# VectorE compares and ScalarE sums the long tiles of a top-k search; the recurrence's masks and small weights are loaded earlier

**Profile.** The page is one execution under the profiler, slowest core; times in us unless marked ns, Lnnn a source line. Parts: engine busy times, 40 slices in busy tenths (PEclk is TensorE's granted clock), DMA queues, the critical chain, the costliest instruction groups (busy, mean ns, idle before and its releaser), DMA issues. The chain is left out here.

```text
span 3905.6 us, 52043 instructions
## 1 busy us (share of the span) xinstructions
PE 3524.5 (90%) x22038; PEld 2771.5 (71%) x22038; DVE 1805.8 (46%) x2956; ACT 824.0 (21%) x1460; POOL 338.8 (9%) x277
## 2 busy tenths in 40 slices
PE   6989667887889899999997698899999999999998
PEld 3757455675667688888886576686667788887877
DVE  2259887443335622223452454432226544444556
ACT  2141122322332500000122143200003311111112
POOL 0000155652000100000000000000000000000000
PEclk8999778998999899999998898999999999999999
DMA  6145400110012311112231000111114111113434
GB/s 198 53 56 172 156 34 18 35 56 12 12 39 75 113 54 49 49 49 81 97 124 56 33 1 22 38 38 33 49 60 145 60 48 49 49 44 113 140 108 146
DMA packets 217112, 270.25 MB, mean 69 GB/s; under 512 B 11084, under 2 KB 177266, under 8 KB 216627
## 3 DMA queue, kind: packets, MB, share of 16 engines
q1 hardware_dynamic: 211595, 247.87, 19.8%
q10 hardware_dynamic: 3192, 11.17, 1.6%
q0 software_dynamic: 2096, 7.87, 0.5%
HBM read 232.80 MB, written 34.08 MB: 68 GB/s over the span
## 5 line engine op out<-in xcount | busy, mean ns | idle before, releaser
L1880 PE MATMUL psum<-hT_hi,wcut_lo 128*128 128x512 f32 x1856 | 591.9, 396 | 30.3 <-DVE hT_lo L1919 17.1
L1882 PE MATMUL psum<-hT_hi,wcut_hi 128*128 128x512 f32 x1856 | 584.4, 392 | 0.0
L1884 PE MATMUL psum<-hT_lo,wcut_hi 128*128 128x512 f32 x1856 | 584.0, 392 | 0.0
L1880 PEld LDWEIGHTS psum<-hT_hi,wcut_lo 128*128 128x128 f32 x1856 | 351.9, 190 | 110.8 <-issue 20.6
L1882 PEld LDWEIGHTS psum<-hT_hi,wcut_hi 128*128 128x128 f32 x1856 | 351.9, 190 | 73.5
L1884 PEld LDWEIGHTS psum<-hT_lo,wcut_hi 128*128 128x128 f32 x1856 | 351.5, 189 | 73.8
L1862 DVE CAST wcut_hi<-raw 128x1024 fp32r<-128x1024 f32 x256 | 177.1, 692 | 488.9 <-PE psum L1884 463.0
L1880 PE MATMUL psum<-wcut_hi,xcut_lo 128*128 128x512 f32 x1120 | 347.8, 392 | 19.0 <-DVE xcut_lo L1998 13.8
L1882 PE MATMUL psum<-wcut_hi,xcut_hi 128*128 128x512 f32 x1120 | 347.1, 391 | 0.0
L1884 PE MATMUL psum<-wcut_lo,xcut_hi 128*128 128x512 f32 x1120 | 346.7, 391 | 0.0
L994 POOL TENSOR_TENSOR st<-st,nhalf 128x1 f32<-128x1 f32 (+1 forms) x77 | 61.7, 809 | 3085.6 <-DVE st L670 3085.6
(11 more groups left out here) (427 smaller groups left out, 4619.7 us busy)
## 6 DMA issues: line engine op xcount, KB each, us to landing
raw<-in_w_ffn_down SPq DMA_DIRECT2D x88, 512.0 KB, 3.5
raw<-in_w_ffn_up SPq DMA_DIRECT2D x66, 512.0 KB, 3.8
slot<-in_ada_w SPq DMA_DIRECT2D x24, 1024.0 KB, 11.2
raw<-in_w_in SPq DMA_DIRECT2D x28, 512.0 KB, 5.4
raw<-in_w_ffn_gate SPq DMA_DIRECT2D x22, 512.0 KB, 3.8
slot<-in_w_in SPq DMA_DIRECT2D x10, 1024.0 KB, 6.5
raw<-in_w_out SPq DMA_DIRECT2D x16, 512.0 KB, 3.6
x_one<-xrow SPq DMA_DIRECT2D x16, 512.0 KB, 2.7
```

Source lines behind the costliest of these rows:

```text
L1880: pe.matmul(outs[i], al, bs[i][0], start=start, stop=False, skip_group_check=True)
L1882: pe.matmul(outs[i], ah, bs[i][0], start=False, stop=False, skip_group_check=True)
L1884: mm = pe.matmul(outs[i], ah, bs[i][1], start=False, stop=stop, skip_group_check=True)
```

**Timings so far.**

| | us |
|---|---|
| median of three runs | 3908.62 (3900.99 to 3909.49) |
| profiled execution, its time | 3907.02 |
| its span | 3905.6 |
| first and last count (line 789) | 284.8 to 577.7 |

**Task.**

```python
topk = min(TOPK_MAX, T // 4)                       # 256
score = jnp.einsum('bth,bths->bts', wi, jax.nn.relu(jnp.einsum('bthd,bsd->bths', qi, ik)))
score = jnp.where(causal[None], score, -jnp.inf)
_, sel = lax.top_k(score, topk)
...
def step(S, inp):                                  # the recurrence, 8 heads of 64 x 64
    r_t, w_t, k_t, v_t, a_t, b_t = inp
    sa = jnp.einsum('bhij,bhj->bhi', S, a_t)
    S = S * w_t[:, :, None, :] + sa[..., None] * b_t[:, :, None, :] + v_t[..., None] * k_t[:, :, None, :]
    return S, jnp.einsum('bhij,bhj->bhi', S, r_t)
```

**Change tried.** The search walks the tiles from the longest to the shortest. For the three long ones (widths 1024, 896, 768) DVE writes only the 0/1 comparison, and ACT sums it, in a generator of its own (`best_sums`) that is drawn in step with DVE's; the three short ones are counted on DVE as before. The count is compared with a wanted count for each column instead of being started at an offset, which adds one small DVE operation in the passes over the exponent. Four yields, not three, are drawn beside each weight step. The write of the latents, and the loads of masks and small weights (with a semaphore `mk` of their own), are issued after the load of weight block 3, behind the last score; the buffers are moved so that this is free of conflicts.

```diff
--- before.py
+++ after.py
@@ -221,7 +221,7 @@
             K.D[n] = Signal(nc, f"landed_{n}")
 
     dma("misc", "rows", "gb", "x0", "x1", "x2", "m2", "prows", "st0", "st1", "spill", "rb", "raw", "prev", "attw", "bias", "hot",
-        "toep0", "toep1", "pos", "wo0", "wo1", "grow", "pp")
+        "toep0", "toep1", "mk", "pos", "wo0", "wo1", "grow", "pp")
     dma(*[f"w{i}" for i in range(NSLOT)], *[f"r{i}" for i in range(4)], *[f"xs{i}" for i in range(4)], *[f"xo{i}" for i in range(4)])
     K.slots = [region(i * SLOT, (i + 1) * SLOT).take("slot", SLOT) for i in range(NSLOT)]
     K.raws = [region(i * 1024, (i + 1) * 1024).take("raw", 1024) for i in range(4)]
@@ -277,7 +277,8 @@
     K.ikT, K.att, K.iw = r.take("ikT", 1024), r.take("att", 8, 456), r.take("iw", 8, 8)
     K.kvB, K.ikB, K.zrow = r.take("kvB", 128), r.take("ikB", 64), r.take("zrow", 12)
     K.oh = r.take("oh", 1152)
-    r = region(M0 + 4096, M0 + 6144)
+    r = region(M0 + 4096, HI0)
+    K.counts = [r.take("counted", 512, dt=BF) for _ in range(3)]
     K.over, K.tied, K.rank = r.take("over", 512, dt=BF), r.take("tied", 512, dt=BF), r.take("rank", 1024)
     K.maskb = region(HI0, HI0 + 2112).take("maskb", 2112, dt=BF)
     K.top = region(W1 - 48, W1).take("top", 8, 6)
@@ -287,10 +288,7 @@
     lo, ph, spare, mlow = region(W0, M0), region(K.P3, W1 - 48), region(0, NSLOT * SLOT), region(M0, M0 + 4096)
     K.muB, K.mx, K.prev, K.rowB = lo.take("muB", 1536), lo.take("mx", 1024), lo.take("prev", 1536), lo.take("rowB", 7, 512)
     MASKS = offs["inv"][0] - offs["cum"][0]
-    K.wlo, K.wg0, K.wg1, K.mk = ph.take("wlo", 512), ph.take("wg", 512), ph.take("wg", 512), ph.take("mk", MASKS)
-    K.front_at = ph.at + -ph.at % 8
     K.sig, K.aa, K.Pi, K.kk, K.Pm, K.tmp = [ph.take(n, 512) for n in ("sig", "aa", "Pi", "kk", "Pm", "tmp")]
-    K.Pes = [ph.take("Pe", 512) for _ in range(3)]
 
     def five(reg, name, n):
         return [reg.take(name, 2, 512).rearrange("p a (w q n) -> p a w q n", w=2, q=4) for _ in range(n)]
@@ -298,8 +296,12 @@
     def heads(reg, name, n):
         return [reg.take(name, 2, 4, 64) for _ in range(n)]
 
+    K.T1 = heads(ph, "T1", 2)
+    assert ph.at == K.P3 + 4096
+    K.wlo, K.wg0, K.wg1, K.mk = ph.take("wlo", 512), ph.take("wg", 512), ph.take("wg", 512), ph.take("mk", MASKS)
+    K.Pes = [ph.take("Pe", 512) for _ in range(3)]
     K.MK, K.XX, K.RR = five(ph, "MK", 2), five(ph, "XX", 2), five(ph, "RR", 3)
-    K.TX, K.T1, K.LV = heads(ph, "TX", 2), heads(ph, "T1", 2), heads(spare, "LV", 2)
+    K.TX, K.LV = heads(ph, "TX", 2), heads(spare, "LV", 2)
     K.PCs, K.sm, K.bon = ph.take("PC", 4, 8), ph.take("sm", 6, 8), ph.take("bon", 5, 8)
     K.aT, K.bT, K.kT = [spare.take(n, 4, 128) for n in ("aT", "bT", "kT")]
     K.rT = [spare.take("rT", 4, 128) for _ in range(3)]
@@ -323,12 +325,10 @@
     r, last = region(HI0 + 4224, W1), region(4 * SLOT, 5 * SLOT)
     K.qa = [r.take("qa", 1024) for _ in range(2)]
     K.qT1 = r.take("qTa", 1024)
+    assert r.at == K.P3
+    K.Mh = [r.take("Mh", 1024) for _ in range(2)]
     K.Lg = [r.take("Lg", 1024) for _ in range(2)]
     K.idbf, K.s1 = r.take("idbf", 64, dt=BF), r.take("sa", 4, 8)
-    assert r.at <= K.front_at
-    r.skip(K.front_at - r.at)
-    K.Mh = [r.take("Mh", 1024) for _ in range(2)]
-    assert r.at <= K.front_at + 6 * 512
     K.ya = r.take("ya", 8, 512)
     e = region(r.at, r.at + 2304)
     r.skip(2304)
@@ -443,6 +443,8 @@
     sp.dma_start(K.oh[0:33, :], I["c_hot"]).then_inc(*D["hot"].up("hot", 16))
     for key in ROW_LOADS:
         ring_load(sp, K, key, *row_weight(K, key))
+        if key == ("rkv", 3):
+            rwkv_weights(sp, K)
         if key == ROW_LOADS[-1]:
             rwkv_constants(sp, K)
 
@@ -758,7 +760,7 @@
         score_vector(v, K, t, 2 * q + 1)
     K.best = best_rows(v, K)
     for i in range(ROWS_FIRST, len(ROW_STEPS) + 1):
-        for _ in range(3 if ROW_STEPS[i - 1][0] == "rkv" else 2):
+        for _ in range(passes_beside(i)):
             next(K.best)
         if ROW_STEPS[i - 1][0] == "mod":
             mod_vector(v, K, ROW_STEPS[i - 1], ROW_BANK[i - 1])
@@ -767,6 +769,10 @@
     v.tensor_copy(K.AB[:, 3, :], K.modc[:, 24:32]).then_inc(*V.up())
 
 
+def passes_beside(i):
+    return 4 if ROW_STEPS[i - 1][0] == "rkv" else 2
+
+
 
 
 
@@ -777,55 +783,82 @@
     return K.scores[:, MOFF[t]:MOFF[t] + (t + 1) * 128]
 
 
-def count_rows(v, K, candidates, start):
-
-    V = K.V
-    for i, t in enumerate(TILES):
-        out = (K.over, K.tied)[i % 2][:, 0:(t + 1) * 128]
-        if i >= 2:
-            v.wait_ge(*V.at(("counted", i - 2)))
+def counted_by(K, t):
+
+    return K.S if t >= 5 else K.V
+
+
+def count_rows(v, K, n, candidates):
+
+    V, S = K.V, K.S
+    for t in TILES[::-1]:
+        i, W = t - 2, (t + 1) * 128
+        a, c = score_tile(K, t), candidates(i)
+        if counted_by(K, t) is S:
+            if t == NT - 1:
+                v.wait_ge(*V.own())
+            v.tensor_scalar(K.counts[t - 5][:, 0:W], a, c, None, ALU.is_ge).then_inc(*V.up(("compared", n, t)))
         else:
-            v.wait_ge(*V.own())
-        v.tensor_scalar(out, score_tile(K, t), candidates(i), start(i), ALU.is_ge, ADD, accum_out=K.top[:, 0, i:i + 1]).then_inc(
-            *V.up(("counted", i)))
+            if t == 2:
+                v.wait_ge(*V.at(("counted", n, 4)))
+            v.tensor_scalar((K.over, K.tied)[t % 2][:, 0:W], a, c, 0.0, ALU.is_ge, ADD, accum_out=K.top[:, 0, i:i + 1]).then_inc(
+                *V.up(("counted", n, t)))
         yield
+    v.wait_ge(*S.at(("counted", n, 5)))
     v.wait_ge(*V.own())
+
+
+def best_sums(s, K):
+
+    for n in range(33):
+        for t in TILES[::-1]:
+            if counted_by(K, t) is K.S:
+                a = K.counts[t - 5][:, 0:(t + 1) * 128]
+                s.wait_ge(*K.V.at(("compared", n, t)))
+                s.activation(a, a, ACT.Copy, accum_out=K.top[:, 0, t - 2:t - 1]).then_inc(*K.S.up(("counted", n, t)))
+            yield
+        if n == 0:
+            yield
 
 
 def best_rows(v, K):
     V, G = K.V, K.G
-    count, sign, first, power_, part, cand, tmp, over = [K.top[:, i, :] for i in range(8)]
+    count, sign, wanted, power_, part, cand, tmp, over = [K.top[:, i, :] for i in range(8)]
     column = lambda a: lambda i: a[:, i:i + 1]
     for t in TILES:
         v.wait_ge(*G.at(("masked", t)))
-    yield from count_rows(v, K, lambda i: 0.0, lambda i: 0.0)
+    yield from count_rows(v, K, 0, lambda i: 0.0)
     v.tensor_scalar(tmp, count, float(TOP), None, ALU.is_lt).then_inc(*V.up())
     v.wait_ge(*V.own())
     v.tensor_scalar(sign, tmp, -2.0, 1.0, MUL, ADD).then_inc(*V.up())
     for i, t in enumerate(TILES):
-        v.tensor_scalar(first[:, i:i + 1], tmp[:, i:i + 1], float(2 * TOP - 1 - (t + 1) * 128), None, MUL).then_inc(*V.up())
+        v.tensor_scalar(wanted[:, i:i + 1], tmp[:, i:i + 1], float((t + 1) * 128 + 1 - 2 * TOP), float(TOP), MUL, ADD).then_inc(*V.up())
     v.wait_ge(*V.own())
     for i, t in enumerate(TILES):
         a = score_tile(K, t)
         v.tensor_scalar(a, a, sign[:, i:i + 1], None, MUL).then_inc(*V.up())
     yield
-    yield from count_rows(v, K, lambda i: 2.0 ** -126, column(first))
-    v.tensor_scalar(power_, count, float(TOP), 2.0 ** -126, ALU.is_ge, MUL).then_inc(*V.up())
-    for n in (64, 64, 32, 16, 8, 4, 2, 1):
+    yield from count_rows(v, K, 1, lambda i: 2.0 ** -126)
+    v.tensor_tensor(tmp, count, wanted, ALU.is_ge).then_inc(*V.up())
+    v.wait_ge(*V.own())
+    v.tensor_scalar(power_, tmp, 2.0 ** -126, None, MUL).then_inc(*V.up())
+    for i, n in enumerate((64, 64, 32, 16, 8, 4, 2, 1)):
         v.wait_ge(*V.own())
         v.tensor_scalar(cand, power_, 2.0 ** n, None, MUL).then_inc(*V.up())
-        yield from count_rows(v, K, column(cand), column(first))
-        v.tensor_scalar(tmp, count, float(TOP), 2.0 ** n - 1.0, ALU.is_ge, MUL).then_inc(*V.up())
-        v.wait_ge(*V.own())
-        v.scalar_tensor_tensor(power_, tmp, 1.0, power_, ADD, MUL).then_inc(*V.up())
+        yield from count_rows(v, K, 2 + i, column(cand))
+        v.tensor_tensor(tmp, count, wanted, ALU.is_ge).then_inc(*V.up())
+        v.wait_ge(*V.own())
+        v.scalar_tensor_tensor(tmp, tmp, 2.0 ** n - 1.0, power_, MUL, MUL).then_inc(*V.up())
+        v.wait_ge(*V.own())
+        v.tensor_tensor(power_, power_, tmp, ADD).then_inc(*V.up())
     v.memset(part, 1.0).then_inc(*V.up())
     for n in range(1, 24):
         v.wait_ge(*V.own())
         v.scalar_tensor_tensor(cand, part, 2.0 ** -n, power_, ADD, MUL).then_inc(*V.up())
-        yield from count_rows(v, K, column(cand), column(first))
-        v.tensor_scalar(tmp, count, float(TOP), 2.0 ** -n, ALU.is_ge, MUL).then_inc(*V.up())
-        v.wait_ge(*V.own())
-        v.tensor_tensor(part, part, tmp, ADD).then_inc(*V.up())
+        yield from count_rows(v, K, 9 + n, column(cand))
+        v.tensor_tensor(tmp, count, wanted, ALU.is_ge).then_inc(*V.up())
+        v.wait_ge(*V.own())
```

(44 more changed lines are left out.)

**Outcome.** The kernel now needs 0.5% less time.

The changed kernel takes 3886.08 us (median of four runs, 3883.39 to 3889.79), the kernel before 3906.46 us beside it: a ratio of 0.995, 95% interval 0.9933 to 0.9967. So it is faster by 20.4 us, about half of what was forecast. The profiled span fell from 3905.6 to 3884.6 us.

A forecast was written before the change was run, and what follows sets the result against it. DVE was taken as the bound where the change acts; 35 us of PE's waits plus 9 from early loads minus 2 gave 42 us, so 3866 us, 8 times in 10 within 3838 to 3894.

The forecast's parts named there:

- A pass would fall from 6.42 to about 4.9 us: DVE's counting pass over six tiles: three long tiles lose the summing form, falling from 3.60 to about 2.0 us.
- ACT's sums, estimated at 3.3 us, would just about hide: ScalarE sums 2,688 elements a pass, an estimated 3.3 us, beside DVE's short tiles, so it just about hides.
- Four and a half passes instead of ten in the recurrence, 44 us freed: The recurrence keeps 27 counting yields instead of 62: 22 us of passes instead of 66, taking 44 us from DVE.
- 9 us at the start from the early loads, 2 us lost to ACT holding back PE's banks in the projections: Earlier mask and weight loads free about 9 us at the recurrence's start; ScalarE holding PE's banks late in projections costs 2.
- PE gets back its two largest waits for DVE, 35 us: In the recurrence, PE can get back its two largest waits for DVE, 20.7 and 14.5 us, counted as 35.
- The sum: Whole kernel: 35 us of PE's waits plus 9 at the start minus 2 for held banks, 42 us gained.
- The way in which it could have ended slower: ScalarE waits for compares: last projections some 30 us later, pass stays 6.4 us, evictions queue; about 3925 us; slower: 0.05.

**Why the prediction named the direction and the parts, and missed the size.**

The main cause: the change did take some 47 us of search off DVE in the recurrence, but only some 6 to 11 us of that reached the end (10.6 by the medians, from 3896.7 us with the early loads alone to 3886.1; 6.3 between the first and the fifth token tile in the profiles). The search ran on into its mask building (43.8 us of DVE) eleven rounds earlier, in rounds with few token tiles where DVE sets the pace, and ACT, which works in order, put its sums ahead of emptying the banks PE waits for. Moving just these two, with the same work, took the kernel from 3886.1 to 3872.9 us, that is from 20.4 to 35.7 us under the kernel before it.

- **A pass would fall from 6.42 to about 4.9 us.** Right: 4.88 us between two passes in the projections. The plain compare of the longest tile took 753 ns, the counting form 1335.
- **ACT's sums, estimated at 3.3 us, would just about hide.** The size was right: 2.89 us in one pass of the projections, 3.18 in the next, with an eviction among them. They hid in part: DVE waited for them ten times in the projections, 13.9 us in all, and not once in the recurrence. There the cost was another one: the sums stood before ACT's own work and waited 14.4 us for DVE's compares.
- **Four and a half passes instead of ten in the recurrence, 44 us freed.** Right: from the start of the recurrence on, the search up to its masks kept DVE busy for 72.5 us before and 25.4 after (overlap taken out). That is 47 us less.
- **9 us at the start from the early loads, 2 us lost to ACT holding back PE's banks in the projections.** The first was right: the first matmul came at 442.33 instead of 451.30 us. With the early loads alone, and the search as it had been, the kernel took 3896.7 us, 12.0 less than before. The second was there in its size but not on the path: PE waited 2.8 us for ACT's evictions in the last modulation steps, where its matmuls had not waited before, yet the last weight block's rows were handed to their store at 424.93 instead of 424.97 us, and the first matmul waited for the load of `muB`.
- **PE gets back its two largest waits for DVE, 35 us.** This is the step that failed. The two waits were 20.7 and 14.5 us before; after, 12.2 and 22.1, and PE's wait for ACT's eviction of `aT` rose from 3.3 to 8.4. To compare stretches, each token tile is marked by the one DVE operation that adds the shift to `mx`. From the first token tile (tile 0) to the fifth (tile 4) all of PE's waits for DVE fell from 60.2 to 48.6 us, by 11.6 and not by 35. The prediction counted work leaving DVE and not what moved up into its place. From tile 0 to tile 2 the recurrence took 107.7 instead of 90.6 us: in the second half of that, DVE was busy for 54.3 of 56.2 us, 38.7 of them with masks. Only behind it, from tile 2 to tile 4, did it win, 92.5 instead of 119.4 us; there PE was busy for 45.5 of the last 51.1 us, and DVE was busy for 25.8. With the masks spread out and the sums behind ACT's own work, PE's waits for DVE came to 33.5 us, 26.7 less than before.
- **The sum.** 42 us were forecast and 20.4 came. By the two profiles, 9.1 us are won up to tile 0, 17.1 lost over two tiles and 26.9 won over the next two, so 18.9 us up to tile 4. By tile 7 it is 24.7, and 21.0 are left at the end of the span. The 5.8 us between tile 4 and tile 7 fall where neither kernel has search work left; there the granted clock was 0.87 before and 0.91 after.
- **The way in which it could have ended slower** was ACT waiting for each compare before it empties PE's banks, so that the last projections come late, the pass stays long and the recurrence's evictions queue behind sums. Only the last of these came, and its size was small: with the sums moved behind ACT's own work, PE's wait of 6.73 us for the first turned bank became 0.78 us, the stretch from tile 0 to tile 4 fell by 3.1 us, and the kernel took 3879.1 us.

With the masks drawn one or two a round, and the sums left where the change put them, the kernel took 3880.1 us: tile 1 to tile 2 fell from 56.2 to 38.6 us, and tile 3 to tile 4 rose from 51.1 to 61.6, where PE again waited 10.7 us for DVE. So even the better placement keeps a part of the masks on the path; how much a still later or thinner drawing would win was not tried.

**What to carry to other kernels.**

When work on a busy engine is made cheaper, look at what follows in that engine's order: it comes forward, and it can land in rounds that have less to hide it. Price the saving by the stretch the next work moves into, not by the waits that stand there now. When a second engine joins in, put its part behind the evictions others wait for, since an engine that works in order passes its wait on to everything behind it.

**What the runs showed of the hardware.**

The plain compare of 1024 columns from float32 to bfloat16 took 753 ns, 0.74 ns a column, and the same with a count 1335 ns, 1.30 a column. The Trainium skill, page "VectorE: DVE Perf Modes", section "What auto-detection actually checks", says that the engine takes its mode 2×_2P for an instruction with a single source if source and destination are in SBUF and their outermost dimensions are both even or equal. For the plain compare the trace agrees with a doubled rate: from 768 to 1024 columns it grew by 140 ns (613 to 753). The counting form, with operands of the same shapes and types, shows no such rate: it grew by 266 ns (1069 to 1335).

That price was paid where POOL was quiet. A compare of the same size took 2740 ns in the mask building when POOL was at work as it began (timelines of the changed kernel, DVE and then POOL, 542 to 556 us):

```profile
546.43 2.74 DVE L874 TENSOR_SCALAR tied<-scores,top 128x1024 bf16<-128x1024 f32 x1
```

```profile
546.27 2.35 POOL L1554 TENSOR_TENSOR prev<-prev,mx 128x1024 f32<-128x1024 f32 x1
548.69 2.68 POOL L1556 TENSOR_TENSOR prev<-prev,muB 128x1024 f32<-128x1024 f32 x1
```

It ended at 549.17, after POOL's first operation had ended at 548.62. With the masks spread over more rounds the same instruction began with POOL quiet and took 747 ns. The Trainium skill, page "SBUF — State Buffer", section "SBUF: two separate sides", says that one pair of ports is an exclusive lock between a DVE operation in a two-port mode and a GpSimd operation: whichever starts first holds it for its whole instruction, and the other waits. The trace agrees, with 2740 against 753 ns.

The granted clock differed in stretches with the same instructions. From the fifth to the eighth token tile (tile 4 to tile 7), without any search work (the changed kernel, then the kernel with the masks spread out and the sums behind ACT's own work):

```profile
650.87:800.81 149.94, 129.61 (x2830) 103.37 (x2826) 73.41 (x95) 47.07 (x75) 97.77 (x67) 0.91 0.11 34
```

```profile
638.91:793.36 154.45, 134.12 (x2834) 107.69 (x2832) 73.32 (x95) 47.25 (x75) 101.03 (x69) 0.88 0.10 33
```

At a mean of 0.91 the stretch took 149.9 us, at 0.88 154.5; both are mixtures of the two levels, 2.4 and 1.2 GHz. Over the profiles of all six kernels the stretch gets longer as the clock falls, from 148.8 us at 0.92 to 155.8 at 0.87 in the kernel before. So a few microseconds of such a comparison go with the clock, in a stretch where the work is the same; what set it off was not isolated.
